# Another order of events in a decoder layer with forgetting attention and pooling, on eight cores

## The edit

The text `ORDER` is another one with the same events. Both texts have 152 splits: 43 of them "*" (GpSimd) before and 58 after; 45 blocks change engine, 30 to GpSimd and 15 to VectorE. `consts` now comes first, and so ScalarE and VectorE wait there for the constants' transfer. The first and last lines of it:

```diff
 ORDER = """
-v,0,1,0 xsplit,0,0,2 v,0,1,1 v,0,0,0 k,0,0,0 +v,0,0 k,0,0,1 v,0,1,2 consts +k,0,0 v,0,1,3 +v,0,1 xsplit,0,2,4
-f,0,0,0 v,0,0,1 +v,0,2 xsplit,0,4,6 v,0,0,2 v,0,0,3 +k,0,1 v,0,0,4 v,0,1,4 f,0,0,1 v,0,0,5 v,0,1,5 xsplit,0,6,8
...
-norm,13 exp,13 +op,1,2 op,0,0,7 k,7,1,1 +op,1,4 *op,1,6 op,1,0,1 k,7,1,2 gated,0,6 +oa,0,0 turn,13 op,1,0,2
-op,1,0,3 !op,0,0 op,1,0,4 *op,1,5 k,7,1,3 !k,7,1 op,1,0,5 op,1,0,6 +op,1,7 *oa,0,1 *oa,1,1 turned,13 +oa,1,0
-+pe,0,1 collect,13 +pe,1,0 op,1,0,7 !op,1,0 *oa,2,0 shift,14 scores,14 +pe,0,0 +oa,3,0 +oa,2,1 norm,14 exp,14
-p_split +oa,5,0 +oa,4,1 +oa,3,1 +oa,4,0 +oa,5,1 oa,0,0 values,13 oa,0,1 turned,14 *oa,7,0 +pe,1,1 oa,1,0
-scores,15 turn,14 pe,0,0,0 pe,0,0,1 oa,1,1 *oa,7,1 shift,15 oa,2,0 +g,0,0 oa,2,1 exp,15 gated,6,7 *g,0,1
-values,14 oa,3,0 oa,3,1 oa,4,0 pe,1,0,0 norm,15 turn,15 oa,4,1 *oa,6,0 oa,5,0 collect,14 values,15 turned,15
-!pe,0,0 oa,5,1 +g,0,6 *oa,6,1 collect,15 oa,6,0 gated,7,8 oa,6,1 pe,1,0,1 oa,7,0 oa,7,1 +g,0,3 *g,0,7 mix
...
+consts xsplit,0,0,2 +k,0,0 *v,0,0 f,0,0,0 v,0,1,0 k,0,0,0 v,0,0,0 xsplit,0,2,4 k,0,0,1 +v,0,1 v,0,0,1 v,0,0,2
+v,0,0,3 v,0,1,1 xsplit,0,4,6 v,0,1,2 f,0,0,1 xsplit,0,6,8 +v,0,2 f,0,0,2 +k,0,1 v,0,1,3 f,0,0,3 v,0,0,4 v,0,1,4
...
+op,0,0,7 +op,1,3 k,7,1,1 op,1,0,0 +op,1,2 *op,1,4 +op,1,5 gated,0,6 op,1,0,1 +op,1,7 +op,1,6 turn,13 k,7,1,2
+op,1,0,2 +oa,1,0 *oa,0,1 op,1,0,3 op,1,0,4 k,7,1,3 !k,7,1 +oa,0,0 *oa,2,0 +oa,3,1 *oa,2,1 op,1,0,5 shift,14
++pe,0,0 *oa,1,1 turned,13 +pe,0,1 *oa,3,0 !op,0,0 +pe,1,0 scores,14 norm,14 p_split op,1,0,6 op,1,0,7 !op,1,0
+oa,0,0 exp,14 +oa,5,1 +oa,4,0 oa,0,1 +oa,4,1 collect,13 oa,1,0 +oa,5,0 scores,15 values,13 +pe,1,1 turned,14
+oa,1,1 turn,14 *oa,7,0 oa,2,0 oa,2,1 oa,3,0 shift,15 *oa,7,1 oa,3,1 pe,0,0,0 oa,4,0 +g,0,0 values,14 exp,15
+pe,0,0,1 gated,6,7 *oa,6,0 pe,1,0,0 norm,15 *g,0,1 oa,4,1 collect,14 oa,5,0 turn,15 oa,5,1 values,15 oa,6,0
+turned,15 pe,1,0,1 +oa,6,1 +g,0,6 collect,15 gated,7,8 oa,6,1 oa,7,0 *g,0,7 +g,0,3 oa,7,1 mix ht,0,0,0 !ht,0,0
...
@@ -931,6 +931,7 @@
                 elif e[0] == "consts":
+                    act.wait_ge(consts_loaded, 16)
                     copy(wf_hl[:, :, 0], wf_raw).then_inc(wf_hi, 1)
@@ -1120,6 +1121,7 @@
                 elif e[0] == "consts":
+                    dve.wait_ge(consts_loaded, 16)
                     dve.tensor_copy(ident_b[:], ident).then_inc(consts, 1)
```

More of the change, by code:

```diff
@@ L112 @@
 ORDER = """
-v,0,1,0 xsplit,0,0,2 v,0,1,1 v,0,0,0 k,0,0,0 +v,0,0 k,0,0,1 v,0,1,2 consts +k,0,0 v,0,1,3 +v,0,1 xsplit,0,2,4
-f,0,0,0 v,0,0,1 +v,0,2 xsplit,0,4,6 v,0,0,2 v,0,0,3 +k,0,1 v,0,0,4 v,0,1,4 f,0,0,1 v,0,0,5 v,0,1,5 xsplit,0,6,8
-v,0,0,6 +v,0,3 k,0,0,2 v,0,0,7 sums,0 v,0,1,6 v,0,2,0 total,0 xsplit,1,0,2 xsplit,1,2,4 k,0,0,3 rinv,0 !v,0,0
-xsplit,1,4,6 spread,0 v,0,3,0 f,0,0,2 v,0,2,1 v,0,2,2 f,0,0,3 xsplit,1,6,8 !f,0,0 v,0,3,1 v,0,1,7 v,0,3,2 loc
-*q,0,1 v,0,2,3 f,0,1,0 total,1 !k,0,0 +q,0,0 rinv,1 !v,0,1 +k,1,0 v,0,3,3 k,0,1,0 +q,0,2 pool_norm window,0
@@ L163 @@
-!pe,0,0 oa,5,1 +g,0,6 *oa,6,1 collect,15 oa,6,0 gated,7,8 oa,6,1 pe,1,0,1 oa,7,0 oa,7,1 +g,0,3 *g,0,7 mix
-ht,0,0,0 !ht,0,0 +g,1,2 +g,0,2 ht,1,0,0 +g,0,5 g,0,0,0 g,0,0,1 *g,0,4 g,0,0,2 !ht,1,0 g,0,0,3 g,0,0,4 +g,1,1
-+g,1,5 g,0,0,5 +g,1,0 g,0,0,6 g,0,0,7 g,1,0,0 g,1,0,1 +g,1,6 +g,1,3 g,1,0,2 *g,1,4 g,1,0,3 g,1,0,4 !g,0,0
-g,1,0,5 g,1,0,6 g,1,0,7 +g,1,7 !pe,1,0 !g,1,0
+consts xsplit,0,0,2 +k,0,0 *v,0,0 f,0,0,0 v,0,1,0 k,0,0,0 v,0,0,0 xsplit,0,2,4 k,0,0,1 +v,0,1 v,0,0,1 v,0,0,2
+v,0,0,3 v,0,1,1 xsplit,0,4,6 v,0,1,2 f,0,0,1 xsplit,0,6,8 +v,0,2 f,0,0,2 +k,0,1 v,0,1,3 f,0,0,3 v,0,0,4 v,0,1,4
@@ new lines @@
+v,0,1,5 +v,0,3 xsplit,1,0,2 v,0,0,5 v,0,0,6 total,0 v,0,0,7 sums,0 v,0,1,6 v,0,2,0 v,0,2,1 k,0,0,2 xsplit,1,2,4
+*k,1,0 rinv,0 !v,0,0 xsplit,1,4,6 v,0,3,0 !f,0,0 xsplit,1,6,8 v,0,1,7 v,0,3,1 !v,0,1 total,1 v,0,2,2 k,0,0,3
+spread,0 v,0,2,3 k,0,1,0 loc v,0,3,2 f,0,1,0 v,0,3,3 sums,1 k,0,1,1 !k,0,0 +q,0,0 rinv,1 v,0,2,4 +q,0,1 +q,0,2
+pool_norm window,0 spread,1 +q,0,3 pool,0 v,0,3,4 window,1 v,0,2,5 v,0,3,5 k,1,0,0 +k,1,1 f,0,1,1 v,0,2,6 pool,1
+pool_hi,0 f,0,1,2 v,0,2,7 f_raw f,0,1,3 v,0,3,6 f_spread window,2 v,0,3,7 !f,0,1 pool_lo,0 k,1,0,1 pool_lo,1
@@ new lines @@
+k,0,1,2 q,0,0,0 q,0,0,1 !v,0,2 pool_hi,1 q,0,0,2 k,0,1,3 f_log q,0,0,3 !v,0,3 f_turn f_act *q,0,4 k,1,0,2
+k,1,1,0 !k,0,1 *q,0,5 f_sum +u,0,1 k,1,1,1 q,0,0,4 q,0,0,5 k,1,0,3 *u,0,0 u,0,0,0 +q,0,7 u,0,0,1 +q,0,6 q,0,0,6
+k,1,1,2 q,0,0,7 u,0,0,2 u,0,0,3 window,3 +u,0,3 +u,0,2 u,1,0,0 *v,1,0 k,1,1,3 !k,1,0 +u,1,0 c8 v,1,0,0 pool,2
+u,1,0,1 +u,1,2 +u,1,1 +v,1,1 v,1,0,1 !u,0,0 pool_hi,2 pool_lo,2 *u,2,0 v,1,0,2 v,1,0,3 !k,1,1 +u,1,3 *u,2,1
+u,1,0,2 u,2,0,0 ut,0,0,0 !q,0,0 u,1,0,3 v,1,1,0 +v,1,2 pool,3 !u,1,0 u,2,0,1 ut,1,0,0 v,1,1,1 +u,2,2 +v,1,3
@@ new lines @@
+pool_lo,3 v,1,0,4 v,1,1,2 !ut,0,0 v,1,0,5 pool_hi,3 v,1,0,6 u,2,0,2 v,1,0,7 !ut,1,0 *u,2,3 +u,3,0 !v,1,0 +u,3,1
+qt,0,0,0 u,3,0,0 !qt,0,0 u,2,0,3 !u,2,0 +u,3,2 v,1,1,3 +u,3,3 cb,0 qt,1,0,0 v,1,1,4 u,3,0,1 !qt,1,0 scores,0
+u,3,0,2 v,1,1,5 u,3,0,3 v,1,1,6 v,1,1,7 v,1,2,0 shift,0 +lin,0,0 v,1,2,1 !u,3,0 *lin,0,1 ut,2,0,0 !v,1,1 !ut,2,0
+v,1,2,2 v,1,2,3 ut,3,0,0 norm,0 exp,0 !ut,3,0 lin,0,0,0 v,1,2,4 lin,0,0,1 v,1,2,5 !lin,0,0 scores,1 *lin,1,0
+turn,0 *lin,1,1 turned,0 v,1,3,0 +k,2,0 v,1,3,1 lin,1,0,0 lin,1,0,1 v,1,3,2 v,1,2,6 v,1,2,7 *z,0,0 v,1,3,3
@@ new lines @@
+v,1,3,4 !v,1,2 *z,0,2 v,1,3,5 *z,0,1 !lin,1,0 values,0 k,2,0,0 shift,1 z,0,0,0 z,0,0,1 +k,2,1 v,1,3,6 v,1,3,7
+collect,0 z,0,0,2 *z,0,3 +z,0,4 scores,2 z,0,0,3 norm,1 k,2,0,1 exp,1 !v,1,3 +z,0,5 turn,1 k,2,0,2 *z,0,7
+z,0,0,4 z,0,0,5 values,1 turned,1 *z,0,6 k,2,0,3 *z,1,0 z,0,0,6 collect,1 z,0,0,7 *z,1,1 !k,2,0 z,1,0,0 !z,0,0
+*z,1,2 shift,2 +z,1,3 +z,1,4 z,1,0,1 k,2,1,0 norm,2 k,2,1,1 zt,0,0,0 exp,2 *z,1,5 k,2,1,2 z,1,0,2 *z,1,7 z,1,0,3
++z,1,6 turned,2 +k,3,0 z,1,0,4 turn,2 k,2,1,3 *q,1,0 !zt,0,0 *q,1,1 z,1,0,5 !k,2,1 z,1,0,6 z,1,0,7 !z,1,0 *q,1,2
@@ new lines @@
+k,3,0,0 values,2 shift,3 scores,3 collect,2 k,3,0,1 +q,1,3 zt,1,0,0 exp,3 *k,3,1 *q,1,4 q,1,0,0 q,1,0,1 norm,3
+!zt,1,0 scores,4 turned,3 q,1,0,2 turn,3 q,1,0,3 +q,1,5 k,3,0,2 k,3,1,0 q,1,0,4 k,3,0,3 shift,4 q,1,0,5 k,3,1,1
++q,1,7 *v,2,0 values,3 k,3,1,2 !k,3,0 +q,1,6 collect,3 v,2,0,0 scores,5 v,2,0,1 +v,2,3 +v,2,1 q,1,0,6 q,1,0,7
++v,2,2 exp,4 k,3,1,3 v,2,0,2 norm,4 !q,1,0 v,2,0,3 !k,3,1 turned,4 turn,4 v,2,1,0 v,2,0,4 shift,5 v,2,0,5
+v,2,0,6 values,4 v,2,0,7 collect,4 v,2,1,1 !v,2,0 qt,2,0,0 !qt,2,0 v,2,1,2 v,2,1,3 qt,3,0,0 v,2,1,4 norm,5
@@ new lines @@
+v,2,2,0 exp,5 v,2,1,5 turn,5 v,2,1,6 +k,4,0 v,2,2,1 !qt,3,0 *zp,0,0 v,2,2,2 turned,5 v,2,1,7 zp,0,0,0 +zp,0,2
+scores,6 v,2,2,3 !v,2,1 values,5 zp,0,0,1 zp,0,0,2 v,2,3,0 +zp,0,1 v,2,3,1 collect,5 v,2,2,4 v,2,2,5 +zp,0,3
+v,2,3,2 v,2,2,6 v,2,2,7 v,2,3,3 scores,7 v,2,3,4 v,2,3,5 shift,6 norm,6 +k,4,1 exp,6 !v,2,2 turn,6 k,4,0,0
+turned,6 v,2,3,6 v,2,3,7 zp,0,0,3 values,6 k,4,0,1 k,4,0,2 k,4,0,3 +zp,0,4 +zp,0,5 !v,2,3 +zp,0,6 zp,0,0,4
+zp,0,0,5 shift,7 +zp,0,7 zp,0,0,6 collect,6 k,4,1,0 zp,0,0,7 turn,7 norm,7 exp,7 +zp,1,0 !k,4,0 *zp,1,1 k,4,1,1
@@ new lines @@
+zp,1,0,0 turned,7 +zp,1,2 *zp,1,3 values,7 k,4,1,2 zp,1,0,1 k,4,1,3 zp,1,0,2 !zp,0,0 +k,5,0 k,5,0,0 !k,4,1
++zp,1,4 *k,5,1 shift,8 k,5,1,0 scores,8 *v,3,1 norm,8 k,5,0,1 exp,8 zp,1,0,3 *zp,1,5 collect,7 *v,3,2 k,5,0,2
+k,5,0,3 turn,8 k,5,1,1 turned,8 values,8 k,5,1,2 +v,3,0 scores,9 !k,5,0 *v,3,3 v,3,0,0 exp,9 v,3,0,1 k,5,1,3
+v,3,0,2 zp,1,0,4 shift,9 v,3,0,3 norm,9 v,3,0,4 turn,9 zp,1,0,5 v,3,0,5 *k,6,0 !k,5,1 v,3,0,6 v,3,0,7 *k,6,1
+scores,10 k,6,0,0 !v,3,0 k,6,0,1 k,6,0,2 +zp,1,7 k,6,0,3 *zp,1,6 turned,9 collect,8 !k,6,0 k,6,1,0 k,6,1,1
@@ new lines @@
+values,9 shift,10 zp,1,0,6 k,6,1,2 scores,11 k,6,1,3 norm,10 turn,10 collect,9 exp,10 zp,1,0,7 v,3,1,0 v,3,1,1
+values,10 turned,10 !k,6,1 v,3,1,2 shift,11 !zp,1,0 v,3,1,3 v,3,2,0 norm,11 v,3,2,1 +k,7,0 v,3,1,4 v,3,3,0
+v,3,2,2 *op,0,0 exp,11 v,3,3,1 turned,11 collect,10 v,3,3,2 v,3,1,5 v,3,3,3 v,3,1,6 turn,11 scores,12 v,3,1,7
+v,3,3,4 v,3,2,3 values,11 shift,12 v,3,2,4 v,3,2,5 !v,3,1 v,3,2,6 +k,7,1 v,3,2,7 v,3,3,5 exp,12 collect,11
+*op,0,2 scores,13 pt,0,0,0 v,3,3,6 !v,3,2 !pt,0,0 v,3,3,7 k,7,0,0 k,7,0,1 norm,12 !v,3,3 *op,0,1 pt,1,0,0
@@ new lines @@
+k,7,0,2 turn,12 op,0,0,0 !pt,1,0 op,0,0,1 +op,0,5 +op,0,3 shift,13 op,0,0,2 k,7,0,3 turned,12 *op,0,4 op,0,0,3
++op,0,6 +op,0,7 values,12 collect,12 +op,1,0 op,0,0,4 k,7,1,0 op,0,0,5 op,0,0,6 norm,13 exp,13 *op,1,1 !k,7,0
+op,0,0,7 +op,1,3 k,7,1,1 op,1,0,0 +op,1,2 *op,1,4 +op,1,5 gated,0,6 op,1,0,1 +op,1,7 +op,1,6 turn,13 k,7,1,2
+op,1,0,2 +oa,1,0 *oa,0,1 op,1,0,3 op,1,0,4 k,7,1,3 !k,7,1 +oa,0,0 *oa,2,0 +oa,3,1 *oa,2,1 op,1,0,5 shift,14
++pe,0,0 *oa,1,1 turned,13 +pe,0,1 *oa,3,0 !op,0,0 +pe,1,0 scores,14 norm,14 p_split op,1,0,6 op,1,0,7 !op,1,0
@@ new lines @@
+oa,0,0 exp,14 +oa,5,1 +oa,4,0 oa,0,1 +oa,4,1 collect,13 oa,1,0 +oa,5,0 scores,15 values,13 +pe,1,1 turned,14
+oa,1,1 turn,14 *oa,7,0 oa,2,0 oa,2,1 oa,3,0 shift,15 *oa,7,1 oa,3,1 pe,0,0,0 oa,4,0 +g,0,0 values,14 exp,15
```

(5 more changed lines are left out.)

## What the kernel has to compute

```python
hn = rms_norm(x, norm_pre)
q, k, v, z_attn, f_logit, u_pool, z_pool = split(hn @ w_in)       # 1024 x4, 16, 1024 x2
log_f = log_sigmoid(f_logit + b_f)
attn = forgetting_attention(q, k, v, log_f) * silu(z_attn)
#   s = q.k/8 + c_t - c_s (c = cumsum(log_f)), causal, softmax, times v
pool = multi_scale_pool(u_pool, w_pool, pool_scale) * silu(z_pool)
#   trailing mean over 2/4/8/16 tokens minus the token, then a 256x256 map per group
mix = concatenate([attn, pool]) @ w_out                            # 2048 -> 1024
h = x + rms_norm(mix, norm_post)
out = h + sigmoid(h @ w_pg) * (p @ w_pe)                           # p has 256 channels
```

## Where the time went without the edit

| | |
|---|---|
| time, median of 2 runs | 381.44 us (380.9 to 381.98) |
| the profiled execution: its own time; span of its slowest core (core 6) | 382.99 us; 380.8 us |
| spans of the eight cores | 372.2 to 380.8 us |
| busy: TensorE; VectorE; ScalarE; GpSimd | 348.1; 256.8; 221.1; 60.4 us |
| high part of a block, ScalarE (L855) | x152, 625 ns |
| low part of a block, VectorE (L1120) | x109, 744 ns |
| low part of a block, GpSimd (L1038) | x43, 1403 ns |
| a block's transfer, issue to landing | 3.6 us median |

### Its profile

How to read it: one execution, slowest core, us unless ns; L and a number is a source line. 1 busy time by engine, 2 the same in 40 slices (tenths; PEclk the granted TensorE clock), 3 DMA queues, 4 the chain that set the end, 5 groups by cost and what they waited for, 6 DMA issues and landing times. The chain is left out here.

```text
span 380.8 us, 5497 instructions; the slowest of 8 cores (372.2 to 380.8 us)
## 1 busy us (share of the span) xinstructions
PE 348.1 (91%) x2062; PEld 299.3 (79%) x2062; DVE 256.8 (67%) x423; ACT 221.1 (58%) x410; POOL 60.4 (16%) x47
## 2 busy tenths in 40 slices
PE   4899999989999999999999999999999985595695
PEld 4788877778999887887999888888998873484573
DVE  1886788998555767858654787755567773875473
ACT  4966838467675657735635475533554464756671
POOL 0000101223201321121201111110000142214230
PEclk9799999999999999999999999999999999786879
DMA  6970124677446598684038574231335689994511
GB/s 199 312 240 2 57 62 105 174 172 164 148 156 171 150 184 184 209 157 139 3 86 166 154 191 134 71 86 40 127 89 133 151 163 248 295 273 157 164 55 55
DMA packets 27465, 55.45 MB, mean 146 GB/s; under 512 B 2960, under 2 KB 3216, under 8 KB 27440
## 3 DMA queue, kind: packets, MB, share of 16 engines
q1 hardware_dynamic: 27440, 55.11, 55.4%
HBM read 54.51 MB, written 0.59 MB: 145 GB/s over the span
## 5 line engine op out<-in xcount | busy, mean ns | idle before, releaser
L855 ACT ACTIVATE w_h<-w_raw 128x512 fp32r<-128x512 f32 x152 | 89.5, 625 | 39.5 <-DMA w_raw<-w 38.9
L1038 POOL TENSOR_TENSOR w_l<-w_raw,w_h 128x512 fp32r<-128x512 f32 x43 | 60.2, 1403 | 310.4 <-ACT w_h L855 310.3
L640 PE MATMUL pj<-w_h,x_h 128*128 128x256 f32 (+1 forms) x280 | 87.0, 311 | 6.2 <-DVE w_l L1120 5.6
L1120 DVE TENSOR_TENSOR w_l<-w_raw,w_h 128x512 fp32r<-128x512 f32 x109 | 78.4, 744 | 16.0 <-ACT w_h L855 15.3
L642 PE MATMUL pj<-w_h,x_l 128*128 128x256 f32 (+1 forms) x280 | 84.3, 301 | 0.0
L641 PE MATMUL pj<-w_l,x_h 128*128 128x256 f32 (+1 forms) x280 | 84.3, 301 | 0.0
L640 PEld LDWEIGHTS pj<-w_h,x_h 128*128 128x128 f32 x280 | 54.2, 194 | 9.2 <-DVE w_l L1120 6.2
L641 PEld LDWEIGHTS pj<-w_l,x_h 128*128 128x128 f32 x280 | 54.3, 194 | 1.9 <-issue 0.2
L642 PEld LDWEIGHTS pj<-w_h,x_l 128*128 128x128 f32 x280 | 54.2, 194 | 1.6
L640 PE MATMUL pj<-x_h,w_h 128*128 128x512 f32 x120 | 48.0, 400 | 0.0
L641 PE MATMUL pj<-x_l,w_h 128*128 128x512 f32 x120 | 46.9, 391 | 0.0
(11 more groups left out here) (219 smaller groups left out, 570.1 us busy)
## 6 DMA issues: line engine op xcount, KB each, us to landing
w_raw<-w SPq DMA_DIRECT2D x152, 256.0 KB, 3.6
cb<-c_scratch SPq DMA_DIRECT2D x16, 512.0 KB, 6.5
x_raw<-xq SPq DMA_DIRECT2D x8, 512.0 KB, 10.3
xn<-x_loc SPq DMA_DIRECT2D x1, 576.0 KB, 14.7
gpost_b<-g_post SPq DMA_DIRECT2D x1, 512.0 KB, 10.2
x_own<-x_own SPq DMA_DIRECT2D x1, 512.0 KB, 11.6
out<-gt SPq DMA_DIRECT2D x2, 256.0 KB, 2.0
cst<-consts_in SPq DMA_DIRECT2D x1, 240.0 KB, 2.9
```

The lines of the kernel that those rows point to most:

```text
L640: pe.matmul(dst, a_h, b_h, start=start, stop=False)
L855: return act.activation(dst, src, ACT.Copy, scale=scale)
L1038: pool.tensor_tensor(slot_at(w_l, m), slot_at(w_raw, m), f32(slot_at(w_h, m)), ALU.subtract)\
L1120: dve.tensor_tensor(slot_at(w_l, m), slot_at(w_raw, m), f32(slot_at(w_h, m)), ALU.subtract)\
```

## On the chip

The edit saved 0.53% of the run time.

The new order takes 379.83 us against 381.58 us before (medians of 43 and 42 runs); the ratio is 0.9947, with a 95% interval of 0.9930 to 0.9965, so it is faster by about 2.0 us (1.3 to 2.7).

The account below looks back on a forecast made before the run. TensorE, busy 348.1 of 380.8 us, was taken as the bound, leaving only some 33 us of idle time to win or lose. The sum was 381.4 - 0.7 (start) - 1.3 (tail) = 379.4 us, range 373 to 387 us.

Parts of the forecast that it names:

- 0.7 us at the start: Start: a forget-gate piece needing no weight block goes first, so TensorE begins at 10.39 us instead of 11.05, giving 0.7 us.
- 1.3 us in the tail: Tail: two attention output pieces, 2.6 us at the low clock, fill the wait before the last transposes; about half returns, 1.3 us.
- In the middle there is hardly a wait to remove: Between start and tail: TensorE has hardly a wait to remove, since its idle time lies at the two ends; no gain counted.
- 15 more low parts on GpSimd: Whole kernel: net 15 more blocks go to GpSimd, taking 11 us off VectorE, which isn't the bound; no gain counted.
- The strongest way to the other side: Tail: GpSimd's low parts late for TensorE five or six times, up to 1.4 us each; 389.5 us; slower by over 2%: 0.09.

## Review

### Why the sum was right and its terms were not

The time was forecast at 379.4 us, 2.0 us below before, from two terms: 0.7 us at the start and 1.3 us in the tail. It came out at 379.83 us (ratio 0.9947, interval 0.9930 to 0.9965), the same 2.0 us. But the gain came from elsewhere; that the sum agreed is chance.

The main cause is in the body of the order (what stands between the start and the tail), mostly from 185 to 309 us, where short waits of TensorE are gone. With the new order up to 309 us and the old tail the kernel is as fast as with all of it (0.9940, interval 0.9916 to 0.9964), while the new tail alone gives 1.0004, the first 25 us alone 0.9997, and the new order up to 185 us alone 1.0006. New from 185 to 309 us alone, the mean span of the eight cores is 1.0 us shorter (0.3 to 1.6), of the 1.3 us (0.7 to 2.0) that all of it up to 309 us gives. In that stretch TensorE was idle 0.89 us before and 0.06 us after on the mean of the cores, and its last matmul that reads x starts at 313.0 and 311.7 us.

- *At the start, 0.7 us, since a forget-gate product that needs no weight block goes first.* The mechanism holds: it goes first, right behind the second low part of x. The first product starts at 10.98 us for 11.13 on the mean of the eight cores; over the profiled kernels it is 10.5 to 11.0 us in the five with the new start and 11.1 to 11.4 in the three with the old one (its engines unchanged), so about 0.6 us earlier. That this reaches the end isn't seen: with the first 25 us alone changed the ratio is 0.9997, and its interval (0.9975 to 1.0019) holds nothing as well as 0.7 us.
- *In the middle there is hardly a wait to remove.* This is the step that failed. From 20 to 309 us the slowest core before had these waits of TensorE (total us, times, longest us):

```profile
PE pj L640 <- POOL w_l L1038: 1.0, 1, 1.0
PE sc L825 <- DVE neg_max L1233: 0.8, 1, 0.8
PE pj L640 <- DVE w_l L1120: 0.7, 1, 0.7
PE sc L640 <- DVE w_l L1120: 0.6, 1, 0.6
PE sc L640 <- POOL w_l L1038: 0.6, 2, 0.4
PE pj L640 <- DVE kf L1071: 0.5, 1, 0.5
```

  They add up to 4.2 us, twice the whole gain. The slices of the page from 20 to 304 us read 9 but for one, and a "9" leaves room for 0.9 us in 9.5. After, the slowest core had a wait of 3.1 us near 79 us, ahead of the first piece of a pooled group, and 0.7 us besides: the early part of the body gave back what it won, the late part did not. On the mean of the cores TensorE's idle time went from 2.2 to 3.5 us between 20 and 185 us, and from 0.89 to 0.06 us between 185 and 309 us.
- *15 more low parts on GpSimd take 11 us off VectorE, which isn't the bound, and so change nothing.* True of the sum (VectorE was busy 256.8 us before and 244.5 after) and false of the places. With the new places and the engines of before the ratio is 1.0049 (1.0026 to 1.0073), slower than before, since near 156 us VectorE waits for a block and makes its low part (1.10 and 1.34 us) ahead of the scaling of a head's probabilities; TensorE stands 2.5 us and its clock falls. With the engines of after in the old places it is 1.0138 (1.0090 to 1.0186). Each half of the change alone is a loss; both together gain.
- *In the tail 1.3 us, since two attention output pieces now fill the wait ahead of the last transposes.* The wait there for the scaled probabilities of the last head, 4.7 us on the slowest core and 1.7 to 4.7 over the eight, did go: after, two cores have 1.0 and 1.8 us of it and the others less. But ScalarE now takes two late blocks ahead of the last k, and TensorE stands 8.2 us for that. With the new tail alone the ratio is 1.0004 (0.9978 to 1.0030), which excludes the 1.3 us (0.9966). So the tail's waits changed places. From the last read of x to the residual it took 42.2 us before and 41.3 after, 41.1 with the old tail behind the new body and 39.6 with the new tail behind the old body; but the old tail also took 40.5 us where only the first 25 us were new, so single executions scatter by more than the 0.9 us between before and after. What holds the tail's length isn't shown. Transfers are a candidate (the DMA engines were busy 0.72 to 0.81 of the time from the last read of x until the last weight block landed, over the cores before), but it wasn't tried with less to transfer.
- *The strongest way to the other side, GpSimd's low parts late in the tail, 389.5 us.* (The sum behind it, 381.4 + 8, is 389.4.) It didn't come: after 309 us TensorE waits for one of them on a single core, 0.9 us, where before it stood 1.2 to 2.2 us for one on each of the eight.

What stays open is the size within the body. From 185 to 309 us idle time accounts for 0.8 us, and the last read of x comes 1.3 us earlier. Over the whole body the idle time doesn't shrink: between the first product and the last read of x TensorE was idle 3.2 us before and 3.7 after, and busy 298.7 and 297.0 us with the same 1886 matmuls; why they took less isn't shown. In time the stretch from 185 to 309 us alone gave 0.9984 with an interval (0.9953 to 1.0014) that holds no gain as well as nearly all of it, and it and the earlier stretch (1.0006) don't add up to what both give together (0.9940). The kernel new up to 185 us ran on another chip, at a lower granted clock (0.954 for 0.962 in before beside it). Which of the short waits carries how much was not separated.

### What to carry to other kernels

When an engine is busy 9 tenths everywhere, sum its waits over the stretch before calling it full: a few of half a microsecond each were worth more here than the large ones of the tail, which only changed places. Moving work off an engine that isn't the bound helps or hurts by where it stands in that engine's queue, right ahead of what the bound engine waits for, so order and engine are to be judged together and not as two changes. And a forecast whose total is right should still be tested term by term.

### What the runs showed of the hardware

**VectorE slows beside GpSimd, by operand.** Over the eight cores of before, the low part of a block on VectorE (both inputs in SBUF) took 0.68 us where no block of GpSimd ran beside it, and 0.91 us on the mean, 1.78 at most, where one did; after, 0.68, 0.92 and 1.83. The median beside GpSimd was 0.69 us, so half of them were hardly slowed. The low part of pT, one of whose inputs is in PSUM, took 0.69 us without and 0.68 with GpSimd beside it. On GpSimd a block went from 1.30 us to 2.4 at most. A wait in the middle of before comes from it. On core 6 of before, VectorE:

```profile
238.95 1.37 DVE L1120 TENSOR_TENSOR w_l<-w_raw,w_h 128x512 fp32r<-128x512 f32 x1 [0.24 <-ACT w_h L855]
240.24 0.68 DVE L1071 TENSOR_TENSOR kf<-pj,rinv_b 128x512 f32<-128x512 f32 x1
```

GpSimd beside it:

```profile
238.48 1.29 POOL L1038 TENSOR_TENSOR w_l<-w_raw,w_h 128x512 fp32r<-128x512 f32 x1 [2.31 <-ACT w_h L855]
```

and TensorE behind it:

```profile
241.06 0.36 PE L640 MATMUL pj<-w_h,x_h 128*128 128x256 f32 x1 [0.53 <-DVE kf L1071]
```

The block on VectorE takes 1.37 us instead of 0.68 since GpSimd's ends only at 239.77; kf, which frees a PSUM bank, is late by that, and TensorE stands 0.53 us. The Trainium skill, page "SBUF — State Buffer", section "Who interferes with whom", says that a VectorE instruction with two SBUF inputs contends with a GpSimd instruction that reads SBUF, and that one with at most one SBUF input, outside the modes that use two ports, doesn't. The trace agrees with both.

**A wait of 2.4 us cost more than itself.** With the engines of before in the new places TensorE stood 2.4 us on core 3 near 157 us, and the granted clock then was 1.2 instead of 2.4 GHz from 159.8 to 163.2 us; the same on six more cores, and not on core 0. In the kernel with the engines alone changed, a wait at 44 us, 2.1 us on the mean and 2.8 to 3.2 on these three cores, was followed by 6.8 us at 1.2 GHz on three cores of eight; the other five, with waits of 1.4 to 1.6 us, kept 2.4 GHz. In the new order a wait near 80 us, 2.6 to 3.3 us of idle time on every core, was followed by 3.4 us at 1.2 GHz on two. The Trainium skill, page "TensorE: Matmul & The Clock Gate", section "Why this matters for your kernels", advises against long idle gaps between bursts of matmuls. The traces agree that waits are followed by the low clock, and show that it can come to some cores and not to others behind the same wait.
